# Mean first, value slots of two samples' pages, and all query-key products on VectorE

## What was changed

Three parts. (1) DVE multiplies all eight key pages of a sample, two pages of a ring place after each other, frees the place and then sums both; GpSimd multiplies none. (2) A ring place holds the same value page number of two samples, instead of two pages of one sample; so two of the four places of a turn are used and freed in each half of `values`, and each half waits for its own two. (3) Order: the first two `scores` and `statistics` come ahead of the loop, among the last convolution rounds of the first two tiles, and the reciprocal of the next turn lies in the middle of a turn; after the loop the mean's matmuls come ahead of the attention projection, the squares after its second tile (before: after its fifth and seventh), and the loads of `w_out` and `w_conv_proj` alternate.

```diff
 sync:
             def load_values(i):
-                for a in range(4):
-                    load_pages(vpages, 2 * a + i // 4, i % 4, 4 + 4 * (i % 2) + a, i // 2 + (0 if i % 2 else K_USES))
+                for j in range(4):
+                    buf = 4 + 4 * (i % 2) + j
+                    sp.wait_ge(free[buf], i // 2 + (0 if i % 2 else K_USES) + 1)
+                    for side in range(2):
+                        s, g = 2 * (2 * (j % 2) + side) + i // 4, 2 * (i % 4) + j // 2
+                        pid = sp.value_load(page_ids[0:1, s * NPG + g:s * NPG + g + 1], ...)
+                        sp.dma_start(ring[:, buf, side * D:(side + 1) * D], vpages[bass.ds(pid, 1), :, :]...)\
+                            .then_inc(full[buf], 16)
...
-            for c in range(4):
+            def load_out(c):
                 sp.wait_ge(free[4 + c], K_USES + V_USES + 1)
                 sp.dma_start(ring[:, 4 + c, :]..., proj_w[2][:, :, 256 * c:256 * (c + 1)]).then_inc(full[4 + c], 16)
+            load_out(0)
             for c in range(4):
                 load_w(proj_w[1][:, :, 256 * c:256 * (c + 1)], SEC + 1, c)
+                if c < 3:
+                    load_out(c + 1)
+            for c in range(4):
                 sp.wait_ge(free[8 + c], V_USES + 1)
                 load_chunk(gate_up(0, c), 8 + c)
 gpsimd:
-            with pool.Fori(0, NS // 2) as i:
-                for par in range(2):
-                    key_products(i * 2 + par, par, i)
 tensor, values(i, odd):
-                if not odd:
-                    for a in range(4):
-                        pe.wait_ge(full[slots + a], 32 * (i // 2 + 1) + (0 if i % 2 else 32 * K_USES))
+                for j in range(2 * odd, 2 * odd + 2):
+                    pe.wait_ge(full[slots + j], 32 * (i // 2 + 1) + (0 if i % 2 else 32 * K_USES))
...
-                        v = ring[:, slots + a, odd * D + half * 512:odd * D + (half + 1) * 512]
+                        c0 = a % 2 * D + half * 512
+                        v = ring[:, slots + 2 * odd + a // 2, c0:c0 + 512]
...
-                        if odd and half:
-                            last.then_inc(free[slots + a], 1)
+                        if a % 2 and half:
+                            last.then_inc(free[slots + 2 * odd + a // 2], 1)
 tensor:
             scores(0)
+            scores(1)
             pe.wait_ge(sem["sample_exps"], 1)
             for i in range(NS):
-                if i + 1 < NS:
+                if 0 < i < NS - 1:
                     scores(i + 1)
...
-            pe.wait_ge(sem["att_done"], 1)
-            pe.wait_ge(sem["smp_out"], 3)
-            project(attT, SEC, sem["gated"], 0, range(0, 5))
-
             pe.wait_ge(sem["conv_done"], 3)
             ... (mean of y_conv)
-            project(attT, SEC, sem["gated"], 0, range(5, 7))
+            pe.wait_ge(sem["att_done"], 1)
+            pe.wait_ge(sem["smp_out"], 3)
+            project(attT, SEC, sem["gated"], 0, range(0, 2))
             pe.wait_ge(sem["norm_helped"], 1)
             ... (mean of the squares)
-            project(attT, SEC, sem["gated"], 0, range(7, 8))
+            project(attT, SEC, sem["gated"], 0, range(2, 8))
 scalar:
             exps(0)
             for i in range(NS):
+                if i == 0:
+                    exps(1)
                 divide(i)
                 copy_probs(i)
-                if i + 1 < NS:
+                if 0 < i < NS - 1:
                     exps(i + 1)
 vector, key_scores(s, par, n_par):
                 for r in range(4):
                     dve.wait_ge(full[4 + r], s * 32 + 32)
-                    tt(prodD[r % 2], ring[:, 4 + r, 0:D], qb[par], ALU.mult)
-                    if r:
-                        pool_page(s, r - 1)
-                    else:
-                        fence()
-                    add_products(s, 2 * r, prodD[r % 2])
-                pool_page(s, 3)
+                    prods = prodD[r % 2], prodE[r % 2]
+                    for j in range(2):
+                        tt(prods[j], ring[:, 4 + r, j * D:(j + 1) * D], qb[par], ALU.mult)
+                    dve.drain().then_inc(free[4 + r], 1)
+                    for j in range(2):
+                        add_products(s, 2 * r + j, prods[j])
 vector, around the loop:
-            conv_rounds(0, 2, range(12, 16))
-            conv_end(0, 2)
-            dve.wait_ge(sem["sample_exps"], 1)
-            v.tensor_reduce(part, S_smp...)
...
-            statistics(0)
+            conv_rounds(0, 2, range(12, 13))
+            statistics(0)
+            conv_rounds(0, 2, range(13, 14))
+            statistics(1)
+            reciprocals(0)
+            conv_rounds(0, 2, range(14, 16))
+            conv_end(0, 2)
+            dve.wait_ge(sem["sample_exps"], 1)
+            v.tensor_reduce(part, S_smp...)
             for i in range(NS):
-                (reciprocal of turn i)
-                if i + 1 < NS:
-                    statistics(i + 1)
-                (four late_rounds)
+                if 0 < i < NS - 1:
+                    statistics(i + 1)
+                (two late_rounds)
+                if i + 1 < NS:
+                    reciprocals(i + 1)
+                (two late_rounds)
...
+            dve.wait_ge(sem["moments_mm"], 1)
+            stt(y_conv, pb[6]..., -1.0 / D, y_conv, ALU.mult, ALU.add).then_inc(sem["norm_steps"], 1)
             dve.wait_ge(sem["gates"], 1)
-            attention_gate 0 to 4, then the mean's step above, then attention_gate(range(5, 7))
+            attention_gate(range(0, 2))
             ... (variance, reciprocal, y_conv scaled)
-            attention_gate(range(7, 8))
+            attention_gate(range(2, 8))
```

More of the change, by code:

```diff
@@ L19 @@
 CAP = 64
-POOL_PAGES = (1, 3, 5, 7)
 SEMAPHORES = """
@@ L25 @@
 small_part small_copied smp_conv_mm logit_mm neg_abs softplus logf_done logf_stored proj_done proj_used q_turned q_copied
-q_stored qb_free kv_turned kv_copied kv_stored prodP_full prodP_free scores_done self_done
+q_stored qb_free kv_turned kv_copied kv_stored scores_done self_done
 after_sums bias_mm sample_exps
@@ L131, in trunk_step @@
         prodD = [early[:, 2 * D:3 * D], asc[:, 0:D]]
-        prodP = [early[:, (3 + i) * D:(4 + i) * D] for i in range(2)]
+        prodE = [early[:, (3 + i) * D:(4 + i) * D] for i in range(2)]
         x_nat = early[:, 5 * D:8 * D].rearrange("p (t d) -> p t d", d=D)
@@ L332, in load_values @@
             def load_values(i):
-                for a in range(4):
-                    load_pages(vpages, 2 * a + i // 4, i % 4, 4 + 4 * (i % 2) + a, i // 2 + (0 if i % 2 else K_USES))
+                for j in range(4):
[3 more added lines that the diff above has]
+                        s, g = 2 * (2 * (j % 2) + side) + i // 4, 2 * (i % 4) + j // 2
+                        pid = sp.value_load(page_ids[0:1, s * NPG + g:s * NPG + g + 1], min_val=0,
+                                            max_val=cache_k.shape[1] - 1)
+                        sp.dma_start(ring[:, buf, side * D:(side + 1) * D],
+                                     vpages[bass.ds(pid, 1), :, :].rearrange("o p n -> (o p) n"))\
+                            .then_inc(full[buf], 16)
             load_values(0)
@@ L448, in _ @@
             pool.drain().then_inc(sem["pool_consts"], 1)
[L451 to L457, removed]
             for par in range(2):
@@ L1336, in _ @@
             dve.sem_inc(sem["qb_free"], 1)
-            dve.sem_inc(sem["prodP_free"], 2)
             dve.sem_inc(sem["gated"], 2)
@@ L1362, in add_products @@
                                        X, ALU.add)
[L1364 to L1367, removed]
             def key_scores(s, par, n_par):
@@ L1459, in _ @@
                ALU.subtract).then_inc(sem["peak_steps"], 1)
-            conv_rounds(0, 2, range(12, 16))
-            conv_end(0, 2)
-            dve.wait_ge(sem["sample_exps"], 1)
-            v.tensor_reduce(part, S_smp[:, :, :].rearrange("p g n -> p n g"), X, ALU.add)\
-                .then_inc(sem["peak_steps"], 1)
             def keep_samples(group):
@@ L1501, in late_round, with reciprocals @@
                     conv_end(tile, 3)
-            statistics(0)
-            done = 0
-            for i in range(NS):
+            def reciprocals(i):
                 dve.wait_ge(sem["exps"], i * 2 + 2)
                 v.reciprocal(psums[i % 2], psums[i % 2]).then_inc(sem["recips"], 1)
+            conv_rounds(0, 2, range(12, 13))
[6 more added lines that the diff above has]
+            dve.wait_ge(sem["sample_exps"], 1)
+            v.tensor_reduce(part, S_smp[:, :, :].rearrange("p g n -> p n g"), X, ALU.add)\
+                .then_inc(sem["peak_steps"], 1)
+            for i in range(NS):
+                if 0 < i < NS - 1:
+                    statistics(i + 1)
+                late_round(4 * i)
+                late_round(4 * i + 1)
                 if i + 1 < NS:
-                    statistics(i + 1)
-                for done in range(LOOP_ROUNDS * i, LOOP_ROUNDS * (i + 1)):
```

(7 more changed lines are left out.)

## What the kernel has to compute

```python
proj = x @ w_in                    # q | k | v | forget | u_val | u_gate | g_attn | g_conv
# samples: cached attention, with a bias from the forget values
s = einsum('bqhd,bkhd->bhqk', q, k_all) * scale + bias
A = einsum('bhqk,bkhd->bqhd', softmax(s), v_all)
# prompt: causal attention, the same bias
# convolution branch
u = u_val * sigmoid(u_gate)
y = causal_depthwise_conv(u, width=31)
B = silu(layer_norm(y))            # over the 1024 channels
mix = (sigmoid(g_attn) * (A @ w_attn_proj) + sigmoid(g_conv) * (B @ w_conv_proj)) @ w_out
x = layer_norm(alpha * x + mix)
x = layer_norm(alpha * x + MoE(x)) # 32 experts, 12 MB of weights each
```

## Baseline

| what | value |
|---|---|
| time, median of 3 runs (lowest to highest) | 1513.37 us (1513.0 to 1515.65) |
| the profiled execution: its own time, its span | 1512.65 us, 1511.1 us |
| PE busy, share of the span | 1424.3 us, 94% |
| DVE busy | 628.8 us, 42% |
| ACT (ScalarE) busy | 283.1 us, 19% |
| POOL busy | 183.2 us, 12% |
| moved by DMA | 526.78 MB, mean 349 GB/s |
| chain that ended last | DMA 43%, PE 42%, DVE 4%, DVE's queue 4%, SyncE's queue 3% |

### Profiler output for the unedited kernel

The page is one execution under the profiler, slowest core; times in us unless marked ns, Lnnn a source line. Parts: engine busy times, 40 slices in busy tenths (PEclk is TensorE's granted clock), DMA queues, the critical chain, the costliest instruction groups (busy, mean ns, idle before and its releaser), DMA issues.

```text
span 1511.1 us, 22202 instructions
## 1 busy us (share of the span) xinstructions
PE 1424.3 (94%) x6871; PEld 667.0 (44%) x6872; DVE 628.8 (42%) x1379; ACT 283.1 (19%) x702; POOL 183.2 (12%) x205
## 2 busy tenths in 40 slices
PE   8988898987899899999999999999999999999996
PEld 6776786334775333333333333333333333333333
DVE  0498998897324332332322323233232232323224
ACT  1102011433201312111211211121121121112111
POOL 1345520000000000100100110000010011001000
PEclk9999999787999899999999999999999999999998
DMA  8799996695930899999999999889999999999843
GB/s 275 233 360 379 378 309 240 234 394 203 349 120 33 338 366 418 418 417 418 417 418 417 418 417 417 335 349 418 419 417 418 417 418 417 417 418 418 353 205 140
DMA packets 148145, 526.78 MB, mean 349 GB/s; under 512 B 21317, under 2 KB 62846, under 8 KB 115323
## 3 DMA queue, kind: packets, MB, share of 16 engines
q1 hardware_dynamic: 112300, 389.69, 66.1%
q0 software_dynamic: 34816, 134.23, 22.4%
q10 hardware_dynamic: 991, 2.40, 0.4%
HBM read 522.83 MB, written 4.40 MB: 349 GB/s over the span
## 4 chain that ended last, share of the span: by engine, by line
DMA 43%; PE 42%; DVE 4%; DVEq 4%; SPq 3%; issue 2%; ACT 1%; POOL 0%; POOLq 0%; ACTq 0%
DMA ring<-in_w_down 26%; DMA ring<-in_w_gate_up 13%; PE pb L895 12%; PE pb L540 9%; PE pb L915 8%; DVEq L1367 3%; PE pb L844 2%; DMA ring<-in_cache_v 2%; PE pb L636 2%; PE pb L878 1%; SPq L268 1%; SPq L266 1%; PE pb L750 1%; DVE S_smp L1361 1%; PE pb L903 1%
## 5 line engine op out<-in xcount | busy, mean ns | idle before, releaser
L895 PE MATMUL pb<-ring,v_nat 128*64 128x512 f32 x2176 | 511.3, 601 | 10.8 <-DMA ring<-in_w_gate_up 9.4
L895 PEld LDWEIGHTS pb<-ring,v_nat 128*64 128x64 f32 x2176 | 144.0, 137 | 276.6 <-issue 256.3
L915 PE MATMUL pb<-ring,proj 128*64 128x512 f32 x1088 | 251.0, 597 | 12.9 <-DMA ring<-in_w_down 12.0
L540 PE MATMUL pb<-xT,ring 128*128 128x264 f32 x1024 | 244.2, 402 | 12.9 <-DMA ring<-in_w_in 11.7
L540 PEld LDWEIGHTS pb<-xT,ring 128*128 128x128 f32 x1024 | 202.4, 199 | 52.9 <-issue 14.5
L493 POOL DMA_DIRECT2D ring<-in_w_down x128 | 91.9, 718 | 1021.9 <-PE pb L915 858.8
L1072 ACT COPY v_nat<-pb 128x512 f32<-128x512 f32 (+1 forms) x108 | 63.0, 586 | 643.0 <-PE pb L844 338.9
L915 PEld LDWEIGHTS pb<-ring,proj 128*64 128x64 f32 x1088 | 73.1, 136 | 159.9 <-issue 130.1
L1747 DVE TENSOR_TENSOR xT<-xT,pb 128x264 f32<-128x264 f32 x256 | 92.7, 424 | 92.9 <-PE pb L878 92.9
L1704 DVE COPY v_nat<-pb 128x512 f32<-128x512 f32 x34 | 23.5, 692 | 192.1 <-PE pb L895 192.1
L844 PE MATMUL pb<-proj,v_nat 128*64 128x512 f32 x408 | 94.7, 597 | 0.7 <-DVE v_nat L1642 0.7
(11 more groups left out here) (297 smaller groups left out, 959.9 us busy)
## 6 DMA issues: line engine op xcount, KB each, us to landing
ring<-in_w_gate_up SPq DMA_DIRECT2D x256, 1024.0 KB, 16.1
ring<-in_w_down POOLq DMA_DIRECT2D x128, 1024.0 KB, 16.3
ring<-in_cache_k SPq DMA_DIRECT2D x64, 512.0 KB, 6.2
ring<-in_cache_v SPq DMA_DIRECT2D x64, 512.0 KB, 8.5
ring<-in_w_in SPq DMA_DIRECT2D x28, 1024.0 KB, 8.8
ring<-q_scratch SPq DMA_DIRECT2D x8, 512.0 KB, 8.1
ring<-in_w_attn_proj SPq DMA_DIRECT2D x4, 1024.0 KB, 12.4
ring<-in_w_out SPq DMA_DIRECT2D x4, 1024.0 KB, 11.6
```

Of the source, the lines that this page charges most:

```text
L540: last = mm(pb[m % 2][:, 0:TOK], w[:, k, (m % 2) * P:(m % 2 + 1) * P], src[:, k, :], start=(k == 0), stop=(k == KT - 1))
L895: last = mm(pb[b][half * CAP:(half + 1) * CAP, :], lhs, ring[:, place, c0:c0 + 512], start=c == 0, stop=c == KT - 1)
L915: last = mm(pb[b][half * CAP:(half + 1) * CAP, :], act_buf[:, 2 * k + t, :], ring[:, place + k, c0:c0 + 512], start=k == 0 and t == 0, sto ...
```

## A guess before measuring

DVE was taken to limit the value loop, with DMA near its limit in the keys. Mean 3.6, bare tail 5.7 less 3, loop waits 1 and perhaps 3 of convolution projection gave about 10 us: 1503 us, between 1495 and 1510.

## Measured

The kernel needs nearly the same time, 0.28% less.

| | before | after |
|---|---|---|
| time, median of 20 runs (lowest to highest) | 1513.95 us (1511.59 to 1516.41) | 1510.15 us (1505.14 to 1512.92) |
| ratio after to before, 95% interval | | 0.9972 (0.9965 to 0.9979) |
| the profiled execution: its own time, its span | 1512.65, 1511.1 us | 1509.34, 1507.7 us |
| busy: PE, DVE, POOL | 1424.3, 628.8, 183.2 us | 1415.8, 634.6, 102.5 us |

The kernel is 3.8 us faster, 0.28%, where 10 us were forecast.

The account below looks back on a forecast made before the run.

Parts of the forecast that it names:

- A sample's keys take 19.6 us again, the stage counts 0 give or take 4: Key stage: DVE doing all products needs about 19.6 us a sample, as before; 0 gain, give or take 4 us.
- Value places freed by halves gain nothing, VectorE is the limit of the loop: Value loop: loads restart some 10 us earlier, but DVE is busy 19.09 of 20 us and its work stays.
- VectorE's waits ahead of the loop shrink by 1 us: Ahead of the value loop: only DVE's waits there shrink, a gain of 1 us.
- The mean's 3.6 us run while the samples' output is being finished: Behind the loop: the normalization's mean runs while the samples' output is being finished, a gain of 3.6 us.
- The bare tail of 5.7 us shrinks to 3: Before the convolution projection: normalization lies under six tiles, leaving the router's bias steps; bare tail 5.7 us falls to 3.
- Perhaps 3 us of the convolution projection: Convolution projection: its 31.52 us could fall to 28.6, eight tiles at 3.57; perhaps 3 us gained.
- What is gained ahead of the experts is kept: Experts at the end: they stream weights from a start that PE reaches, so earlier gains were expected to be kept.

## Afterwards

### Why 10 us were forecast and 3.8 came

The main cause: one part of the change gained 5.9 us and another one took 3.8 of them back. Taking the squares of the LayerNorm early puts reciprocal, scaling and Silu under six projection tiles; with the old order behind the loop put back alone the kernel took 1516.19 us instead of 1510.15. The early `scores` and `statistics` make VectorE wait for TensorE at the head of a loop that VectorE fills. With the old start of the loop put back alone (and with it the place of the reciprocals), the stage from the subtraction of the samples' peak to VectorE's last masking of the loop was 112.0 us instead of 115.8, as in the kernel before, and the time 1507.48 us, with intervals that overlap a little.

Of the 10 us forecast, the 2.7 of the tail came; of the 3.6 of the LayerNorm's mean only 0.99 could be had; 1.3 of 3 came at the convolution projection; and the loop's start cost 3.8 where 1 was to be gained. Point by point:

- *A sample's keys take 19.6 us again, the stage counts 0 give or take 4.* Right: 19.7 and 20.2 us for the first two samples. GpSimd's half of the products had cost VectorE about what it saved it: a multiplication took 2 to 3 us when both worked, and takes 1.22 us now. The Trainium skill (GPSIMD Engine Reference, Specifications) says that GpSimd's access to SBUF is shared with VectorE and contended by VectorE instructions with two SBUF inputs; the trace agrees, as the multiplications were stretched and the one-input sums took 1.21 us in both kernels. The stage up to the peak came out 1.4 us shorter in the profile, though VectorE's last sum ended 1.0 us later (215.7 instead of 214.6): what shrank is a wait for TensorE behind the keys, from 4.9 to 2.6 us. With GpSimd's half put back alone the kernel took 1512.63 us, intervals overlapping, so a gain here isn't settled.
- *Value places freed by halves gain nothing, VectorE is the limit of the loop.* Right: with the old places put back alone 1508.92 us, no difference.
- *VectorE's waits ahead of the loop shrink by 1 us.* This step failed: they grew from 3.2 to 6.1 us, and peak to masking from 111.98 to 115.78 us. Before, VectorE did four convolution rounds and the sum of the samples' exponentials while TensorE made the first pair of scores, so that it waited only for the second pair and for the first pair's exponentials. After, it stands in front of each of the first four halves, with less work between them than a half takes on TensorE. The first half took 1.7 us there, the later ones 2.9 to 3.2, since the granted clock there was 0.50, its lower level, 1.2 GHz, although TensorE is shown busy for 10.00 of 10 us (258 to 268 us): it had come from full projection tiles, waited 0.77 us and then did only small matmuls of 16 and 64 rows. The forecast had no price for these waits.
- *The mean's 3.6 us run while the samples' output is being finished.* This step failed too: only 0.99 us of idle time lay there before, and a matmul in the bare stretch is TensorE's work wherever it stands. With the mean moved behind two tiles and the squares behind four, masking to convolution projection was 47.5 us instead of 45.8: 1.7 us more, of which 0.99 are the idle time and 0.7 the clock, where the forecast's step asks for 3.6.
- *The bare tail of 5.7 us shrinks to 3.* Right, 5.35 to 2.68 us by the traces (end of the last tile's and the small transposes' work to the convolution projection). In the stretch from masking to the convolution projection, 4.6 us shorter, the rest is an earlier start of TensorE's matmuls for the samples' own heads (1.34 instead of 3.16 us after the masking), the gap of 0.99 us behind them closed, and 0.9 us lost to the clock: before, the lower clock cost the first five tiles 3.0 us (20.84 us, at full clock 17.8), after, it cost own heads 1.7 and the mean 2.2. The earlier start and the slower own heads don't come from the new order: with the old one put back alone they began 1.35 us after the masking as well, and took 3.58 us. TensorE had waited 6.3 us for VectorE just ahead. Kept busy in that wait, it did own heads and mean at full clock, 1.84 and 3.81 us, where the timeline after has 3.57 and 5.87.
- *Perhaps 3 us of the convolution projection.* Mis-sized: 31.52 to 30.24 us. A wait of 2.3 us for the router's bias remained ahead of it and the granted clock fell (0.83 from 410 to 416 us). In three runs with the same wait (the old start of the loop, TensorE's wait filled, the mean moved) the clock stayed at 1.00 there and it took 28.55 us; why it falls in one kernel and not in the other is open.
- *What is gained ahead of the experts is kept.* For this change, yes: `w_out` to the end took 1063.1 us before and 1063.2 after. It doesn't hold without end: in the four runs in which `w_out` began earliest, at 440.5 to 443.3 us, that part took 1064.7 to 1065.9 us. Why is open; no run isolated it.

Of the clock the Trainium skill (TensorE: Matmul & The Clock Gate, What's actually happening) says that the lower rate is the default and that activity releases the full one. The trace agrees behind the loop: 0.62 granted behind the 6.3 us of waiting, 1.00 with the wait filled, and the two lengths of the own heads' matmuls, 3.57 and 1.84 us, are almost in the ratio of the two levels. The stretch of small `scores` matmuls, shown busy throughout at 0.50, doesn't fit it as simply.

### What to carry to other kernels

When work is pulled ahead so that a second engine can start earlier, ask whether the engine that fills the stage now stands in front of results that used to be ready: here a start of TensorE's values 4.4 us sooner (265.82 instead of 270.22) was worth nothing, and VectorE's stage grew by 3.8 us. An operation is hidden only to the extent of idle time on its own engine: the mean could gain 0.99 us, not 3.6. Moving other engines' chain under TensorE's matmuls is a gain: 2.7 us of tail here. And price matmuls that follow a wait, or that follow small matmuls, at the clock that the rows grant there.

### What the runs showed of the hardware that was not expected

TensorE's clock was at its lower level in a stretch in which the profile has it busy throughout: 258 to 268 us, 10.00 of 10 us busy with small `scores` matmuls, granted clock 0.50. And one stage came out within 1.5 us in all six kernels that shared its start (peak to masking, 114.3 to 115.8 us), while whole times of one kernel spread over 8 us (1505.14 to 1512.92): stages of one profile each told the parts of this change apart where the ratios' intervals overlapped.
